# Seven block products for eight in feed-forward chunk 1 and in half of the contraction of the output projection's later column parts

### What does this kernel compute?

```python
x = x + jnp.einsum('bse,ed->bsd', mixed, w_out[l])
h2 = _rmsnorm(x, ffn_norm[l])
ff = jax.nn.silu(jnp.einsum('bsd,df->bsf', h2, w_gate[l])) * jnp.einsum('bsd,df->bsf', h2, w_up[l])
x = x + jnp.einsum('bsf,fd->bsd', ff, w_down[l])
```

### Which lines change?

The set form is used in two more places of each layer. In chunk 1 three of its units become sets (contraction tiles 0 to 2 with 4 to 6), five stay pairs. In the output projection four of the eight units of column parts 2 and 3 become sets (tiles 0 to 3 with 12 to 15), the first of them being the first unit of these parts (U_PAIR). VectorE therefore makes the mixed tokens of the output projection (`mix_sums`, `token_rests`, with a rounding by ScalarE between them), the sums of these weights, and afterwards joins the products (`combine_out`, `add_pair`); the layer's second family of mixed tokens is made for the feed forward as before. Part 2's residual add moves from after the unit before last to after half of the last one.

```diff
+SECOND_SETS, SECOND_PAIRS = (3, 4, 6), (0, 1, 2, 5, 7)
+SECOND_TILES = (8, 9), (10, 11), (12, 13), (3, 7), (14, 15)
+OUT_SETS, OUT_PAIRS = (0, 2, 3, 5), (1, 4, 6, 7)
+OUT_TILES = 4, 6, 8, 10
+U_PAIR = U_OUT + 8
...
+                def out_set(n, q):
+                    s = n % 4
+                    pe.wait_ge(lo_made[s], made(layer * QUADS + n // 4, n))
+                    raw = [(blocks(w_hi[s])[:, b, :], blocks(w_lo[s])[:, b, :]) for b in range(4)]
+                    summed = [(sums_hi[sums_of(n)][:, b, :], sums_lo[sums_of(n)][:, b, :]) for b in range(3)]
+                    mixed_x = [(xs_hi[:, b, q, :], xs_lo[:, b, q, :]) for b in range(4)]
+                    first, last = q == 0, q == len(OUT_SETS) - 1
+                    if first:
+                        need(xs_made, 2, 1)
+                        for r in range(4):
+                            b = norm_bank(layer, "norm2", r)
+                            pe.wait_ge(bank_free[b], ROUND[layer, ("norm2", r)][b] + 1)
+                    product(7, mixed_x[0], summed[1], first, last)
+                    product(5, mixed_x[2], summed[0], first, last)
+                    if first:
+                        need(x_added, X_ADDS, ADDS + NT)
+                    product(0, mixed_token(0, q), raw[0], first, False)
+                    product(1, mixed_x[3], raw[2], first, False)
+                    if first:
+                        need(x_added, X_ADDS, ADDS + 2 * NT)
+                    product(2, mixed_token(1, q), summed[2], first, False)
+                    product(4, mixed_token(0, 12 + q), raw[1], first, last)
+                    product(6, mixed_x[1], raw[3], first, last).then_inc(used[s], 1)
+                def out_pair(n, m):
+                    s = n % 4
+                    pe.wait_ge(lo_made[s], made(layer * QUADS + n // 4, n))
+                    last = m == len(OUT_PAIRS) - 1
+                    for part in range(2):
+                        for i in range(2):
+                            for t in range(NT):
+                                b = 2 * part + i
+                                mm = product(2 * t + part, mixed_token(t, OUT_TILES[m] + i),
+                                             (blocks(w_hi[s])[:, b, :], blocks(w_lo[s])[:, b, :]),
+                                             2 * t + part == 3 and m + i == 0, last and i == 1)
+                        if last and part == 0:
+                            mm.then_inc(out_half, 1)
+                    mm.then_inc(used[s], 1)
+                for i in range(8):
+                    if i in OUT_SETS:
+                        out_set(U_PAIR + i, OUT_SETS.index(i))
+                    else:
+                        out_pair(U_PAIR + i, OUT_PAIRS.index(i))
+                    hook(U_PAIR + i)
+                need(out_added, 4, 4)
...
+                def gate_up_second():
+                    n0 = U_SECOND
+                    for i in range(8):
+                        if i == 0:
+                            pe.wait_ge(silu_made, layer * (FF_CHUNKS * NT) + NT)
+                        if i in SECOND_SETS:
+                            q = SECOND_SETS.index(i)
+                            set_unit(n0 + i, q, 1, 0, False, q == len(SECOND_SETS) - 1, own=q == 0)
+                        else:
+                            m = SECOND_PAIRS.index(i)
+                            pair_unit(n0 + i, SECOND_TILES[m], 0, [m == 0] * 4, m == len(SECOND_PAIRS) - 1, by_token=m == 0)
+                        if i == 1:
+                            ff_turn(0, TURN_BANKS)
...
+                    if n == U_OUT + 5:
+                        need(xs_raw, 2, 1)
+                        act.activation(xs_hi[:, :, :, :], xs[:, :, :, :], ACT.Copy).then_inc(xs_hi_made, 1)
+                    if n == U_PAIR + OUT_SETS[-1]:
+                        complete(n)
+                        act.activation(out_sums[0][:, :], bank[4][:, :], ACT.Copy).then_inc(out_kept, 1)
...
+                def mix_sums():
+                    link(vec.tensor_tensor(x_whole[:, 0:4, :], xt_hi[:, 0:4, :].bitcast(F32), xt_lo[:, 0:4, :].bitcast(F32),
+                                           ALU.add))
+                    link(vec.tensor_tensor(x_whole[:, 4:8, :], xt_hi[:, 12:16, :].bitcast(F32),
+                                           xt_lo[:, 12:16, :].bitcast(F32), ALU.add))
+                    sums_of_tokens()
...
+                def token_rests(nth):
+                    need(xs_raw, 2, nth)
+                    need(xs_hi_made, 2, nth)
+                    vec.tensor_tensor(xs_lo[:, :, :, :], xs[:, :, :, :], xs_hi[:, :, :, :].bitcast(F32), ALU.subtract)\
+                       .then_inc(xs_made, 1)
+                def combine_out():
+                    complete(U_PAIR + OUT_SETS[-1])
+                    need(out_kept, 1, 1)
+                    first, both, col2, col3, last = out_sums
+                    vec.tensor_tensor(both[:, :], bank[6][:, :], first[:, :], ALU.subtract).then_inc(out_chain, 1)
+                    need(out_chain, 3, 1)
+                    vec.tensor_tensor(col2[:, :], bank[7][:, :], both[:, :], ALU.add).then_inc(out_chain, 1)
+                    vec.tensor_tensor(col3[:, :], bank[5][:, :], both[:, :], ALU.add)
+                    need(out_chain, 3, 2)
+                    vec.tensor_tensor(last[:, :], bank[5][:, :], col2[:, :], ALU.add).then_inc(out_chain, 1)
+                    need(out_chain, 3, 3)
+                    for t, c, x, op in ((0, 2, first, ALU.add), (1, 2, col2, ALU.subtract), (0, 3, col3, ALU.add),
+                                        (1, 3, last, ALU.add)):
+                        cols = resid[:, t, c * NCH:(c + 1) * NCH]
+                        vec.tensor_tensor(cols, cols, x[:, :], op).then_inc(out_added, 1)
+                def add_pair():
+                    need(out_added, 4, 4)
+                    for c in (2, 3):
+                        if c == 2:
+                            need(out_half, 1, 1)
+                        else:
+                            complete(U_FF - 1)
+                        for t in range(NT):
+                            cols = resid[:, t, c * NCH:(c + 1) * NCH]
+                            vec.tensor_tensor(cols, bank[2 * t + c - 2][:, :], cols, ALU.add).then_inc(x_added, 1)
+                if layer == 0:
+                    opening()
+                for n in range(U_FF):
+                    if layer and n < 2:
+                        norm_lo("norm1", range(4 + 2 * n, 6 + 2 * n), layer)
+                        if n == 1:
+                            mean_square(0)
+                    if n == U_OUT + 6:
+                        token_rests(1)
+                    if U_OUT + 6 <= n < U_PAIR:
+                        add_to_resid(n % 2, n % 2, n)
+                    if n == U_PAIR + OUT_SETS[-1] + 1:
+                        combine_out()
+                    if n == U_FF - 1:
+                        add_pair()
+                    for name, arg in HOOKS.get(n, []):
+                        if name in steps:
+                            steps[name](arg)
+                    if (1 if layer == 0 else 0) <= n < U_FF - LEAD + 1:
+                        prepare(n + LEAD)
+                    if n == U_OUT + 5:
+                        mix_sums()
```

More of the change, by code:

```diff
@@ L71 @@
 U_BODY = U_SECOND + BODY
-FIRST_SET = 2
-U_PEEL = U_BODY + BODY * (FF_CHUNKS - 1 - FIRST_SET)
+FIRST_SET = 1
+LOOP_FROM = 2
+U_PEEL = U_BODY + BODY * (FF_CHUNKS - 1 - LOOP_FROM)
 U_LAST = U_PEEL + BODY
@@ L255 @@
 NEG = -1e30
-ACT_LINKS, VEC_LINKS = 9, 68
+ACT_LINKS, VEC_LINKS = 9, 72
 SET_CHUNKS = FF_CHUNKS - FIRST_SET
@@ L337, in program @@
         kept = [arena(f"kept{i}", [P, NCH], F32, 32 * SEQ + NCH * i) for i in range(5)]
[L338 to L341, removed]
+        sums = [arena(f"sums{i}", [P, 3, NCH], F32, at * SEQ) for i, at in enumerate(SUMS_AT)]
+        sums_lo = [arena(f"sums_lo{i}", [P, 3, NCH], F32R, at * SEQ) for i, at in enumerate(SUMS_AT)]
+        sums_hi = [arena(f"sums_hi{i}", [P, 3, NCH], F32R, at * SEQ) for i, at in enumerate(SUMS_HI_AT)]
+        x_whole = arena("x_whole", [P, 2 * K_SET, SEQ], F32, 73 * SEQ)
+        out_sums = [arena(f"out_sums{i}", [P, NCH], F32, 73 * SEQ + NCH * i) for i in range(5)]
         stage_x = arena("stage_x", [P, 4 * NCH], F32, 60 * SEQ)
@@ L463, in made, with sets_of @@
             return quad + 1 - (n % 4 < 2)
+        def sets_of(n):
+            return OUT_SETS if n < U_FF else SECOND_SETS if n < U_BODY else SETS
         def in_set(n):
-            return U_BODY <= n < U_LAST and (n - U_BODY) % BODY in SETS
+            if n < U_FF:
+                return n - U_PAIR in OUT_SETS
+            return U_SECOND <= n < U_LAST and (n - U_SECOND) % BODY in sets_of(n)
         def sums_of(n):
-            return SETS.index((n - U_BODY) % BODY) % 3
+            return 3 + OUT_SETS.index(n - U_PAIR) % 3 if n < U_FF else sets_of(n).index((n - U_SECOND) % BODY) % 3
         def set_index(n):
```

(138 more changed lines are left out.)

67 lines of the change are left out of this document (24 added, 43 removed).

### What did one profiled run look like?

How to read it: one execution, slowest core, us unless ns; L and a number is a source line. 1 busy time by engine, 2 the same in 40 slices (tenths; PEclk the granted TensorE clock), 3 DMA queues, 4 the chain that set the end, 5 groups by cost and what they waited for, 6 DMA issues and landing times.

```text
span 2185.8 us, 27167 instructions
## 1 busy us (share of the span) xinstructions
PE 2167.3 (99%) x10844; PEld 1846.9 (84%) x10844; DVE 1680.3 (77%) x1888; ACT 1073.4 (49%) x1128; POOL 24.0 (1%) x24
## 2 busy tenths in 40 slices
PE   9999999999999999999999999999999999999998
PEld 7899988888888888888788999888888888888886
DVE  5576774758898888889655867746688898888886
ACT  5454543545454445445453645435455454445443
POOL 0000000000000000000000000000000000000000
PEclk9999999999999999999999999999999999999999
DMA  7543455556655565665555434555556656565664
GB/s 256 179 139 118 145 173 193 174 192 197 206 192 193 195 207 192 197 206 193 188 180 170 145 111 160 174 177 192 192 194 198 205 192 193 197 206 192 200 203 154
DMA packets 221103, 402.78 MB, mean 184 GB/s; under 512 B 13376, under 2 KB 53600, under 8 KB 220896
## 3 DMA queue, kind: packets, MB, share of 16 engines
q1 hardware_dynamic: 220304, 400.90, 56.0%
q10 hardware_dynamic: 720, 0.78, 0.1%
HBM read 399.54 MB, written 2.10 MB: 184 GB/s over the span
## 4 chain that ended last, share of the span: by engine, by line
PE 96%; DMA 1%; DVE 1%; issue 1%; ACT 1%; SPq 0%; POOLq 0%; POOL 0%; ACTq 0%; DVEq 0%
PE bank L1004 18%; PE bank L1006 18%; PE bank L1005 18%; PE bank L683 11%; PE bank L685 11%; PE bank L684 11%; PE bank L643 2%; DMA stage<-in_w_in 1%; PE bank L808 1%; DMA stage<-in_w_down 0%; PE bank L749 0%; PE bank L872 0%; PE bank L860 0%; PE bank L750 0%; PE bank L751 0%
## 5 line engine op out<-in xcount | busy, mean ns | idle before, releaser
L1501 DVE TENSOR_TENSOR w_lo<-stage,w_hi 128x2048 fp32r<-128x2048 f32 (+3 forms) x325 | 693.6, 2136 | 312.1 <-ACT w_hi L1148 311.6
L1148 ACT ACTIVATE w_hi<-stage 128x2048 fp32r<-128x2048 f32 (+3 forms) x325 | 581.0, 1790 | 434.3 <-DMA stage<-in_w_down 202.6
L683 PE MATMUL bank<-w_hi,xt_hi 128*128 128x512 f32 (+4 forms) x1176 | 425.9, 362 | 4.3 <-DVE xt_lo L1562 3.1
L685 PE MATMUL bank<-w_hi,xt_lo 128*128 128x512 f32 (+4 forms) x1176 | 418.8, 356 | 0.0
L684 PE MATMUL bank<-w_lo,xt_hi 128*128 128x512 f32 (+4 forms) x1176 | 418.4, 356 | 0.0
L1004 PE MATMUL bank<-w_hi,xt_hi 128*128 128x512 f32 x720 | 280.3, 389 | 0.0
L1006 PE MATMUL bank<-w_hi,xt_lo 128*128 128x512 f32 x720 | 280.1, 389 | 0.0
L1005 PE MATMUL bank<-w_lo,xt_hi 128*128 128x512 f32 x720 | 280.1, 389 | 0.0
L1004 PE MATMUL bank<-w_hi,f_hi 128*128 128x512 f32 x696 | 273.3, 393 | 1.7 <-DVE kept L1986 1.4
L1006 PE MATMUL bank<-w_hi,f_lo 128*128 128x512 f32 x696 | 271.1, 390 | 0.0
L1005 PE MATMUL bank<-w_lo,f_hi 128*128 128x512 f32 x696 | 271.0, 389 | 0.0
(11 more groups left out here) (258 smaller groups left out, 2716.3 us busy)
## 6 DMA issues: line engine op xcount, KB each, us to landing
stage<-in_w_gate SPq DMA_DIRECT2D x176, 512.0 KB, 3.8
stage<-in_w_up SPq DMA_DIRECT2D x176, 512.0 KB, 4.7
stage<-in_w_down SPq DMA_DIRECT2D x174, 512.0 KB, 4.6
stage<-in_w_in SPq DMA_DIRECT2D x96, 384.0 KB, 3.7
stage<-in_w_out SPq DMA_DIRECT2D x64, 512.0 KB, 4.3
stage<-in_w_in SPq DMA_DIRECT2D x54, 512.0 KB, 4.5
stage<-in_w_in SPq DMA_DIRECT2D x16, 320.0 KB, 3.5
stage<-in_w_q_b SPq DMA_DIRECT2D x12, 384.0 KB, 3.6
```

The costliest lines, as they stand in the source:

```text
L683: pe.matmul(acc, a, wh[:, i, :], start=first and i == 0, stop=False)
L685: mm = pe.matmul(acc, b, wh[:, i, :], start=False, stop=last and i == len(kts) - 1)
L1148: act.activation(w_hi[s][:, 0:kts * cols], stage[s][:, 0:kts * cols], ACT.Copy).then_inc(hi_made[s], 1)
L1501: vec.tensor_tensor(w_lo[s][:, 0:kts * cols], stage[s][:, 0:kts * cols], w_hi[s][:, 0:kts * cols].bitcast(F32), ALU.subtract).then_inc(lo_ ...
```

### What were the times without the change?

| | |
|---|---|
| median of 3 runs | 2186.85 us (2186.13 to 2187.51) |
| the profiled execution's own time | 2187.57 us |
| its span | 2185.8 us |
| TensorE (PE) busy | 2167.3 us, 99% |
| VectorE (DVE) busy | 1680.3 us, 77% |
| ScalarE (ACT) busy | 1073.4 us, 49% |
| granted TensorE clock, mean | 0.998 of full |
| share of TensorE in the chain that ended last | 96% |

### What was predicted before the run?

TensorE, busy for 99% of the span, was taken to bound the kernel. 2186.85 us less 4.1 (chunk 1) plus 12.2 (output projection) gave 2195; the prediction was 2194.5 us, between 2184 and 2201, slower at 0.65.

### What happened to the run time?

The changed kernel takes 2199.99 us (median of 5 runs, 2196.93 to 2200.59) against 2186.92 us before (also 5 runs).

What follows compares the result with a forecast made beforehand.

Steps and rivals of the forecast that it cites:

- The chain on VectorE: Output projection, first set: weights prepared, token sums, ScalarE's rounding, rests; ends about 343.4 us, TensorE wants it at 338.4.
- The next two losses: Output projection: 2 us more before the first set's fifth product; two further sets make the fourth unit wait another 1.8 us.
- The loss of 6.1 us net per layer: Output projection: about 8.8 us lost in waits for 2.7 us saved by its sets; 12.2 us in all.
- Chunk 1: Three sets a layer, mixed tokens already there, VectorE has time: 4.1 us saved over both layers.
- the sum: Whole kernel: 2186.85 less 4.1 us for chunk 1 plus 12.2 us for the output projection, 2195 us.
- The lower clock: Rival in a follow-up, after the output projection's wait: without it the stretch falls 1.2 and 2.3 us, time about 2196.5 us.

### Why was the prediction right?

The main cause of the slowdown: in the output projection VectorE makes the mixed tokens too late, and TensorE stands still for them. It shows in one number: with that making left out, the same sets in the same places take the stretch around the output projection (from the last transposes of the mixing to the first of the second norm) from 67.6 to 59.25 us in each layer, where the kernel before takes 61.23 us. Twice 8.3 us is more than the whole slowdown of 13 us; with them gone the kernel is 0.22% faster than before in place of 0.52% slower.

Point by point:

- The time was forecast at 2194.5 us, between 2184 and 2201, and came out at 2200.0 us: slower, as forecast, near the upper edge.
- The chain on VectorE was forecast to end at about 343.4 us, 5.0 us after TensorE wants the tokens. In the changed kernel's trace it ends at 345.55 us, and TensorE, idle since 340.5 us, goes on at 345.66 us: a wait of 5.16 us. That both are some 2 us later stems from the opening (below). ScalarE's rounding of the tokens, taken at 1.8 us from a mean over several shapes, took 1.91 us, and VectorE's wait for it 2.04 us.
- The next two losses were forecast as 2 us behind the residual add of part 1 and 1.8 us behind the third set. The first came out as 1.8 us: the twelve matmuls from 345.66 to 350.20 us take 4.54 us where 12 x 0.227 us are 2.72, and 0.2 us of it is waiting, most of the rest slower matmuls. The second is a wait of 1.47 us. The loss of 6.1 us net per layer was measured as 6.4 and 6.3 us.
- That these waits are one chain, and not a property of the sets, is what moving the token sums to an earlier place shows: VectorE's chain got 2.64 us shorter, the stretch 2.65 us, and the kernel about 6 us (ratio to the kernel before 1.0024 in place of 1.0052).
- Chunk 1 was forecast to give its nine matmuls a layer back in full, 4.1 us in both layers. The changed kernel shows 1.5 and 1.6 us; with the output projection put back as it was, chunk 1 gives 1.3 us a layer and the kernel 2.4 us in all (interval of its ratio 0.9980 to 0.9999). So this term was sized at 4.1 us where the changed kernel shows 3.1. The sets themselves do give the 2.0 us a layer: each of layer 1 takes 4.76 us from its first matmul to the next unit's, which is 21 x 0.227. What is missing is a hand-over that the sum didn't have: chunk 0's down projection, which follows, now has to wait until VectorE has begun to join the products of chunk 1's sets. In layer 0 the first join runs from 480.76 to 481.44 us, and the down projection starts at 481.70 us, 0.44 us after the matmul before it in place of 0.227. In layer 1 it is the same: the join ends at 1570.28 us, the down projection starts at 1570.54 us, 0.50 us after the matmul before it. With some 0.1 us of slower matmuls behind each of these starts, and in layer 0 about 0.2 us in the first set, where a product starts at 459.55 us just behind the rests of chunk 0's products (459.50), this makes up the missing 0.5 and 0.4 us. It is read from the traces and the kernel's waits; no run tried it apart.
- The rest of the distance to the forecast: the two profiled executions lie 12.5 us apart where the sum had 8.1. Of these 4.4 us, 1.0 is chunk 1's shortfall, 0.5 the output projection, 2.1 the opening, 2.0 the second norm and chunk 0, and 0.3 the end, less 1.5 us in the chunks 2 to 10 of layer 0 and the mixing behind them, where a wait of 1.4 us that the kernel before has near the end of layer 0 is gone. That 2200.0 us lies within the range thus owes something to luck: these parts pull both ways, and some belong to one execution only.
- The opening's 2.1 us arise in the first 173 us, ahead of anything that was changed: 1.4 us by 22 us, where TensorE's clock fell behind a wait of 2.9 us for low parts of the tokens, and 0.65 us by the end of the early projections, where a wait for a weight unit is 1.3 us in place of 0.6. Three of the four kernels of the experiments, whose opening is the same, have that wait of 2.9 us too, keep the full clock behind it and pass the end of the mixing at 320.8 to 321.2 us, as the kernel before does (321.0; it waits 1.7 us there). The fourth lost the clock there as well and passes at 323.5 us. So the lateness belongs to the execution, not to the change.
- At the second norm and chunk 0 of layer 1, 1.9 us arise: TensorE waits 1.6 us for the norm's tokens (0.7 us before) and 0.8 us for chunk 0's products. The first wait fits part 2's later residual add, for which ScalarE's squares wait ahead of the rounding of the tokens; neither was tried apart. This place of layer 1 takes 58.94 us in the kernel before and 59.00 us with the output projection put back; in the kernels that have its sets it takes 60.83 us (changed), 59.14 us (TensorE kept busy), 60.19 us (token sums moved) and 62.82 us (no token sums), one execution each. It is longer in all four, by 0.2 to 3.9 us; why so unequally stays open.

The lower clock was the strongest rival. After the wait TensorE runs at 1.2 GHz for six matmuls in layer 0 and ten in layer 1, the latter 4.4 us. In this place they cost nothing: with 22 extra matmuls that fill the wait the clock stayed at 1.00, and the stretch took 67.58 and 67.57 us, as with the clock fallen (67.61 and 67.57 us), for VectorE's residual add and third set came no earlier. The Trainium skill, "TensorE: Matmul & The Clock Gate", section "Wait — 56ns, not 53.3ns?", gives 426.7 ns from start to start for 512 columns at that clock; the trace has 0.42 to 0.43 us and agrees. Its section "HAM oscillation — how this bites in real kernels" charges half of the throttled time to the wall clock; by that rule the 4.4 us of slow matmuls in layer 1 would cost an estimated 2.2 us, which the two equal stretches do not bear out.

### What carries over to other kernels?

Fewer products on the busiest engine pay only if the helper engine has its new inputs ready when they are wanted: for the first use of a new operand add up the helper's in-order chain from the moment its data is there, the hand-over to the other engine and back included, and compare its end with the row at which the busy engine arrives. Here 16.6 us of such work started 11.4 us ahead of its use, though VectorE was busy for only 77% of the span. Where a hand-over stands in the chain, put independent work of the same engine into it; one moved call gave back about half of the loss (ratio 1.0024 in place of 1.0052).

### What was not expected of the hardware?

The granted clock fell to half in a wait of 5.2 us and stayed there for six to ten matmuls after it, yet the kernel with the clock kept up was no faster: the matmuls that ran faster only waited longer for VectorE. In another place slow matmuls did cost. With the token sums left out, TensorE waits 1.9 us for the second norm's tokens in layer 1, and the matmuls from 1463.63 to 1466.62 us follow each other by 0.42 to 0.43 us, at a granted clock of 0.63 from 1464 to 1468 us; this is part of the 62.82 us that the place takes there, against 58.94 us before.

And the same wait doesn't always bring the clock down. At 15 to 18 us all five changed kernels wait 2.9 us; two executions run the matmuls behind it at the lower clock. Granted clock there (the last three columns are TensorE's clock, DMA share and GB/s), the changed kernel first:

```profile
18.00:21.00 3.00, 3.00 (x8) 0.52 1.05 390
```

and the kernel with the token sums moved between:

```profile
18.00:21.00 3.00, 3.00 (x15) 1.00 1.05 391
```

The same 3 us hold 8 matmul records in the one and 15 in the other. The changed kernel is 1.4 us or more behind the three that kept the clock by 22 us; that much comes and goes between executions, and the changed kernel's five lie 3.7 us apart (2196.93 to 2200.59).
